# Attention steps ordered head pair by head pair, a second bias table, and four reordered places

### Which function is being tuned?

```python
h = rms_norm(x, g_pre)                      # x: 2048 x 1024
proj = h @ w_in                             # q, k, v, z of two attentions, merge gates
ya = chunked_relbias_attention(qa, ka, va, rel_bias) * silu(za)   # 8 heads of 64, 9 chunks of 64 keys
yb = sliding_window_gqa_sinks(qb, kb, vb, sinks) * silu(zb)       # 8 query, 2 key heads, 2 chunks
merged = gates[:, :, 0] * (ya @ w_branch_a) + gates[:, :, 1] * (yb @ w_branch_b)
out = x + rms_norm(merged @ w_out, g_post)

# chunked_relbias_attention: dist = query - key, clipped to +-256
scores = q @ k.T * HEAD_DIM ** -0.5 + rel_bias[:, dist]
p = softmax(where(valid, scores, -1e30))
```

### What does the change do?

The steps go head pair by head pair: step s is now head pair s // 2 of row tile s % 2. GpSimd no longer rewrites `bias`; `kept` holds the second tile's values for key tiles 1 and 3 from the start, and a step of the second tile makes two passes per head, over the key tiles 0, 2, 4 with `bias` and 1, 3 with `kept`, then takes the larger maximum.

Four places are reordered. The second z gate (tanh on ScalarE, product on VectorE) stands before the loop. In the last step the turned y of the step before is read ahead of the weight split. The column sums stand behind three of the six row tiles. The last three units of the output projection run row tile by row tile, with the tail following, and one operation fewer in the Newton step.

```diff
 pool (GpSimd)
-            for i, x in enumerate(MOVED):
-                pool.tensor_copy(kept[:, :, i, :], bias[:, :, x * P:x * P + P]).then_inc(bias_ready, 1)
+            pool.tensor_scalar(kept[:, :, 0, :], bias[:, :, P:2 * P], halo_mask[:, 2:3], None, ALU.add).then_inc(bias_ready, 1)
+            pool.tensor_copy(kept[:, :, 1, :], bias[:, :, 3 * P:4 * P]).then_inc(bias_ready, 1)
...
-            for hp in range(HP):
-                pool.wait_ge(scores_read, 2 * hp + 2)
...
-                o.then_inc(bias_moved, 1)
 act (ScalarE)
                 if u == U_Z[1][1]:
                     exps(0)
+                    z_half(1)
             for i in range(STEPS):
-                split_hi(U_G + 2 * i + 2)
-                if i == 0:
-                    z_half(1)
-                elif i % 2 == 0:
+                if i < STEPS - 1:
+                    split_hi(U_G + 2 * i + 2)
+                if i and i % 2 == 0:
                     gate_half(i // 2 - 1)
                 if i:
                     y_high(i - 1)
+                if i == STEPS - 1:
+                    split_hi(U_G + 2 * i + 2)
                 p_turned(i)
 dve (VectorE), softmax_args
-                t, hp = divmod(s, HP)
+                hp, t = divmod(s, TO)
...
                 if t:
-                    dve.wait_ge(bias_moved, hp + 1)
-                for j in range(2):
...
+                    for j in range(2):
+                        dve.tensor_tensor_reduce(a_tiles(pa[:, par, j, :])[:, 0::2, :], a_tiles(scores[j][:, SC_A:SC_A + A_KEYS])[:, 0::2, :],
+                                                 a_tiles(bias[:, 2 * hp + j, :])[:, 0::2, :], 1.0, -3e38,
+                                                 ALU.add, ALU.max, rmax[:, j:j + 1]).then_inc(part_max, 1)
+                        dve.tensor_tensor_reduce(a_tiles(pa[:, par, j, :])[:, 1::2, :], a_tiles(scores[j][:, SC_A:SC_A + A_KEYS])[:, 1::2, :],
+                                                 kept[:, 2 * hp + j, :, :], 1.0, -3e38,
+                                                 ALU.add, ALU.max, rmax[:, 4 + j:5 + j]).then_inc(scores_read, 1)
+                    dve.wait_ge(part_max, 2 * hp + 2)
+                    dve.wait_ge(scores_read, 2 * s + 2)
+                    dve.tensor_tensor(rmax[:, 0:2], rmax[:, 0:2], rmax[:, 4:6], ALU.max).then_inc(joint_max, 1)
+                    dve.wait_ge(joint_max, hp + 1)
 dve, before and in the loop of steps
                     softmax_args(0)
+                    z_gate(1)
             for i in range(STEPS):
-                split_lo(U_G + 2 * i + 2)
-                if i == 0:
-                    z_gate(1)
-                else:
+                if i < STEPS - 1:
+                    split_lo(U_G + 2 * i + 2)
+                if i:
                     y_low(i - 1)
+                if i == STEPS - 1:
+                    split_lo(U_G + 2 * i + 2)
                 inverse(i)
 dve, tail
-                refine(newton_o, 3 * t, r0[:, t:t + 1], var[:, t:t + 1], rstd_o[:, t:t + 1])
+                dve.scalar_tensor_tensor(out=square_v, in0=guess, scalar=v, in1=guess, op0=ALU.mult, op1=ALU.mult).then_inc(newton_o, 1)
...
+                dve.scalar_tensor_tensor(out=rstd_o[:, t:t + 1], in0=square_v, scalar=-3.0, in1=guess,
+                                         op0=ALU.add, op1=ALU.mult).then_inc(newton_o, 1)
 pe (TensorE), last quarter of the first projection
-                    if k == KT - 1:
-
-                        pe.wait_ge(diag_ready, TS)
...
                     for tile in range(TS):
+                        if k == KT - 1 and tile == TS // 2:
+
+                            pe.wait_ge(diag_ready, TS)
...
 pe, end of the output projection
             for t in range(TO):
-                pe.wait_ge(lo_ready, UNITS - 1)
-                out_part(UNITS - 2, t)
-                pe.wait_ge(lo_ready, UNITS)
-                out_part(UNITS - 1, t).then_inc(row_done, 1)
+                for u in range(UNITS - 3, UNITS):
+                    pe.wait_ge(lo_ready, u + 1)
+                    mm = out_part(u, t)
+                    if u != UNITS - 2:
+                        mm.then_inc(row_done, 1)
```

More of the change, by code:

```diff
@@ L159, in build_program @@
         nsink, _ = sb("nsink", [P, 2, HP])
-        rmax, _ = sb("rmax", [P, 4])
+        rmax, _ = sb("rmax", [P, 6])
         nmax, _ = sb("nmax", [P, 4])
@@ L205, in build_program @@
             sem("va_act"), sem("va_dve"), sem("vb_staged"), sem("vb_turned"), sem("vb_read")
-        bias_moved = sem("bias_moved")
         k_scaled, k_hi, k_done = sem("k_scaled"), sem("k_hi"), sem("k_done")
@@ L210, in build_program @@
         qk_done, biased_b, scores_read = sem("qk_done"), sem("biased_b"), sem("scores_read")
+        part_max, joint_max = sem("part_max"), sem("joint_max")
         nmax_a, max_b, nmax_b, sink_arg = sem("nmax_a"), sem("max_b"), sem("nmax_b"), sem("sink_arg")
@@ L222, in build_program @@
         tail_full, stored = sem("tail_full"), sem("stored")
-        def rows_done(h, t):
-            return (row_done, t + 1) if h else (unit_done, U_O + 6)
         BIAS_OPS = len(MOVED) + TH + 2
@@ L315, in _ @@
             pool.memset(bias[HD:P, :, 0:CHUNK], MASKED).then_inc(bias_ready, 1)
-            pool.wait_ge(bias_ready, BIAS_OPS)
-            for hp in range(HP):
-                pool.wait_ge(scores_read, 2 * hp + 2)
[L320 to L323, removed]
-                    else:
-                        o = pool.tensor_copy(moved, kept[:, 2 * hp:2 * hp + 2, i, :])
-                o.then_inc(bias_moved, 1)
             for t in range(TO):
@@ L414, in square @@
             def square(n):
-                h, t = divmod(n, TO)
-                act.wait_ge(*rows_done(h, t))
+                t, h = divmod(n, 2)
+                act.wait_ge(row_done, n + 1)
                 if n:
@@ L575, in z_gate, with a_tiles @@
                                              in1=ps[:, BANK_Z[br] + t, :], op0=ALU.add, op1=ALU.mult).then_inc(z_done, 1)
+            def a_tiles(cols):
+                return cols.rearrange("p (a n) -> p a n", n=P)
             def softmax_args(s):
-                t, hp = divmod(s, HP)
+                hp, t = divmod(s, TO)
                 par = s % 2
@@ L590, in softmax_args @@
                 if t:
-                    dve.wait_ge(bias_moved, hp + 1)
-                for j in range(2):
[L593 to L596, removed]
+                    for j in range(2):
[9 more added lines that the diff above has]
+                    dve.wait_ge(joint_max, hp + 1)
+                else:
+                    for j in range(2):
+                        dve.tensor_tensor_reduce(pa[:, par, j, :], scores[j][:, SC_A:SC_A + A_KEYS],
+                                                 bias[:, 2 * hp + j, :], 1.0, -3e38,
+                                                 ALU.add, ALU.max, rmax[:, j:j + 1]).then_inc(scores_read, 1)
+                    dve.wait_ge(scores_read, 2 * s + 2)
                 dve.tensor_scalar(nmax[:, 0:2], rmax[:, 0:2], -1.0, None, ALU.mult).then_inc(nmax_a, 1)
@@ L606, in inverse @@
             def inverse(s):
-                t, par = s // HP, s % 2
+                t = par = s % TO
                 dve.wait_ge(exp_sink, s + 1)
@@ L669, in weigh @@
             def weigh(h, t):
-                dve.wait_ge(out_sq, h * TO + t + 1)
-                dve.tensor_tensor(out_rows[:, t, h * HALF:h * HALF + HALF], ps[:, 2 * h + t, :],
-                                  gpost[:, h * HALF:h * HALF + HALF], ALU.mult).then_inc(weighed, 1)
+                dve.wait_ge(out_sq, 2 * t + h + 1)
+                dve.scalar_tensor_tensor(out=out_rows[:, t, h * HALF:h * HALF + HALF], in0=ps[:, 2 * h + t, :], scalar=-0.5,
+                                         in1=gpost[:, h * HALF:h * HALF + HALF], op0=ALU.mult, op1=ALU.mult).then_inc(weighed, 1)
             first_unit(0)
@@ L774, in _ @@
             for t in range(TO):
+                v, guess, square_v = var[:, t:t + 1], r0[:, t:t + 1], r1[:, t:t + 1]
                 weigh(0, t)
[L776 to L780, removed]
+                dve.tensor_scalar(ssq[:, 0, t:t + 1], ssq[:, 0, t:t + 1], 1.0 / D, 16 * EPS, ALU.mult, ALU.add).then_inc(sq_sum, 1)
+                dve.wait_ge(out_sq, 2 * t + 2)
+                dve.wait_ge(sq_sum, t + 1)
+                dve.scalar_tensor_tensor(out=v, in0=ssq[:, 1, t:t + 1], scalar=1.0 / D, in1=ssq[:, 0, t:t + 1],
                                          op0=ALU.mult, op1=ALU.add).then_inc(var_o, 1)
@@ L783, in _ @@
                 dve.wait_ge(pow_o, t + 1)
-                refine(newton_o, 3 * t, r0[:, t:t + 1], var[:, t:t + 1], rstd_o[:, t:t + 1])
-                dve.wait_ge(weighed, TO + t + 1)
+                dve.scalar_tensor_tensor(out=square_v, in0=guess, scalar=v, in1=guess, op0=ALU.mult, op1=ALU.mult).then_inc(newton_o, 1)
+                dve.wait_ge(newton_o, 2 * t + 1)
+                dve.scalar_tensor_tensor(out=rstd_o[:, t:t + 1], in0=square_v, scalar=-3.0, in1=guess,
```

(15 more changed lines are left out.)

### What did one profiled run look like?

The page is one execution under the profiler, slowest core; times in us unless marked ns, Lnnn a source line. Parts: engine busy times, 40 slices in busy tenths (PEclk is TensorE's granted clock), DMA queues, the critical chain, the costliest instruction groups (busy, mean ns, idle before and its releaser), DMA issues.

```text
span 276.8 us, 3880 instructions; the slowest of 8 cores (274.2 to 276.8 us)
## 1 busy us (share of the span) xinstructions
PE 263.8 (95%) x1519; PEld 230.8 (83%) x1519; DVE 175.5 (63%) x331; ACT 139.6 (50%) x236; POOL 25.5 (9%) x31
## 2 busy tenths in 40 slices
PE   6799999999999999999799999999999899999990
PEld 5688869888889999988698989989898788888880
DVE  1586056435457887977878567585775446778556
ACT  3374836153135766583665581844736434453530
POOL 2000010000000992001011010000000000000000
PEclk9999999999999999999999999999999999999998
DMA  6999986998569454555422223200006976552004
GB/s 135 298 337 328 354 269 166 168 170 210 233 177 355 152 170 168 191 173 212 138 89 76 100 78 130 78 0 2 0 0 215 305 295 232 171 153 76 2 0 152
DMA packets 13330, 45.39 MB, mean 164 GB/s; under 512 B 1520, under 2 KB 2544, under 8 KB 13184
## 3 DMA queue, kind: packets, MB, share of 16 engines
q1 hardware_dynamic: 11952, 39.33, 42.9%
q10 hardware_dynamic: 1360, 5.82, 9.3%
HBM read 44.07 MB, written 4.22 MB: 174 GB/s over the span
## 4 chain that ended last, share of the span: by engine, by line
PE 76%; DMA 9%; SPq 5%; DVE 4%; issue 2%; ACT 2%; POOL 1%; POOLq 0%; DVEq 0%; ACTq 0%
PE ps L795 20%; PE ps L796 20%; PE ps L797 20%; DMA x_sq<-x_rows 7%; PE ps L877 6%; DMA w_raw<-w 3%; PE ps L857 2%; PE ps L846 2%; PE ps L848 2%; SPq L241 2%; SPq L259 2%; DVE w_lo L513 1%; PE ps L885 1%; PE ps L869 1%; SPq L238 1%
## 5 line engine op out<-in xcount | busy, mean ns | idle before, releaser
L339 ACT ACTIVATE w_hi<-w_raw 128x1024 fp32r<-128x1024 f32 x57 | 60.3, 1060 | 61.2 <-PE ps L797 55.1
L513 DVE TENSOR_TENSOR w_lo<-w_raw,w_hi 128x1024 fp32r<-128x1024 f32 x57 | 70.5, 1246 | 19.9 <-ACT w_hi L339 19.5
L795 PE MATMUL ps<-w_hi,act_hi 128*128 128x512 f32 x170 | 69.0, 406 | 1.5 <-DVE act_lo L531 1.5
L797 PE MATMUL ps<-w_hi,act_lo 128*128 128x512 f32 x170 | 66.5, 391 | 0.0
L796 PE MATMUL ps<-w_lo,act_hi 128*128 128x512 f32 x170 | 66.2, 390 | 0.0
L796 PE MATMUL ps<-act_lo,w_hi 128*128 128x256 f32 (+2 forms) x144 | 44.8, 311 | 0.0
L795 PE MATMUL ps<-act_hi,w_hi 128*128 128x256 f32 (+2 forms) x144 | 44.7, 311 | 0.0
L797 PE MATMUL ps<-act_hi,w_lo 128*128 128x256 f32 (+2 forms) x144 | 44.6, 309 | 0.0
L795 PEld LDWEIGHTS ps<-w_hi,act_hi 128*128 128x128 f32 x170 | 32.0, 188 | 7.5 <-issue 1.9
L797 PEld LDWEIGHTS ps<-w_hi,act_lo 128*128 128x128 f32 x170 | 31.9, 188 | 7.0
L796 PEld LDWEIGHTS ps<-w_lo,act_hi 128*128 128x128 f32 x170 | 32.1, 189 | 5.7
(11 more groups left out here) (123 smaller groups left out, 344.8 us busy)
## 6 DMA issues: line engine op xcount, KB each, us to landing
w_raw<-w SPq DMA_DIRECT2D x57, 512.0 KB, 4.8
x_sq<-x_rows SPq DMA_DIRECT2D x6, 512.0 KB, 17.8
rel_rows<-rel_line ACTq DMA_DIRECT2D x1, 3072.0 KB, 24.6
xt_raw<-xt SPq DMA_DIRECT2D x7, 384.0 KB, 10.5
bias<-rel_rows ACTq DMA_DIRECT2D x1, 2560.0 KB, 13.6
x_rows<-x_rows SPq DMA_DIRECT2D x2, 512.0 KB, 5.9
out<-out_rows SPq DMA_DIRECT2D x4, 192.0 KB, 2.0
w_raw<-w SPq DMA_DIRECT2D x2, 256.0 KB, 5.0
```

Source lines behind the costliest of these rows:

```text
L339: act.activation(w_hi[:, u % SLOTS, :], w_raw[:, u % RAW_SLOTS, :], ACT.Copy).then_inc(hi_ready, 1)
L513: dve.tensor_tensor(w_lo[:, u % SLOTS, :], w_raw[:, u % RAW_SLOTS, :], as_f32(w_hi[:, u % SLOTS, :]), ALU.subtract).then_inc(lo_ready, 1)
L795: pe.matmul(out_ap, lh, rh, start=start, stop=False)
L797: return pe.matmul(out_ap, ll, rh, start=False, stop=stop)
```

### How long did it take before?

| what | value |
|---|---|
| time, median of 3 runs | 281.98 us (281.02 to 296.0) |
| time of the profiled execution | 278.89 us |
| its span, slowest core (all cores) | 276.8 us (274.2 to 276.8) |
| TensorE busy | 263.8 us, 95% |
| TensorE weight loads busy | 230.8 us, 83% |
| VectorE busy | 175.5 us, 63% |
| ScalarE busy | 139.6 us, 50% |
| GpSimd busy | 25.5 us, 9% |
| TensorE, VectorE busy from 148 to 160 us | 12.00, 8.24 us |
| TensorE, VectorE busy from 184 to 196 us | 12.00, 8.23 us |

### Did it help?

Change in run time: +0.6%.

| | before | after |
|---|---|---|
| median of 20 runs each | 280.38 us | 282.39 us |
| ratio, 95% interval | | 1.006 (1.0038 to 1.0082) |
| profiled execution: time, span of the slowest core | 278.89, 276.8 us | 283.64, 281.5 us |
| spans of the eight cores | 274.2 to 276.8 us | 273.3 to 281.5 us |
| mean granted clock of the eight cores | 0.992 to 0.997 | 0.974 to 0.997 |

The ratio leaves disturbed executions out, in which a die runs at a lower clock throughout; the medians of 20 hold them. The kernel became slower by 0.6%, while the fastest core of its profiled execution (273.3 us) was faster than any in that of the kernel before (274.2). What grew is the spread between the cores, in span and in the granted clock of TensorE.

A forecast was written before the change was run, and what follows sets the result against it. TensorE was taken to bound the kernel, busy 263.8 of 276.8 us, so only its waits could be won. Terms -0.5 - 0.7 - 0.2 + 0.4 = -1.0 us; forecast 281.0 us, range 278.5 to 283.5.

The forecast's parts named there:

- TensorE would come 1.5 us earlier and wait there: First attention step, value products: with the z gate finished early, TensorE arrives 1.5 us sooner and waits for VectorE's copy of turned weights.
- That this wait only gives the gain back: First attention step: the 1.5 us wait covered by the early z gate comes back ahead of the value products.
- 0.7 us more for VectorE in each second-tile step: Second tile's softmax, four steps: two reductions per head and a joint maximum take VectorE an estimated 0.7 us more each.
- the first step's products start 0.4 us later: First attention step: the longer softmax follows the late copy, so value products start at about 141.2 us, 0.4 us later.
- Later steps hid the longer softmax: Attention steps after the first: the longer softmax is hidden, since VectorE is busy only 8.2 of 12 us there.
- 0.5 us at the column sums: First projection: column sums placed behind three row tiles cover TensorE's wait for the diagonals, a gain of 0.5 us.
- 0.7 us at the seventh step's y: Reading the seventh step's turned y ahead of the weight split covers a TensorE wait, a gain of 0.7 us.
- 0.2 us in the tail: Tail: one of three Newton operations goes, a gain of 0.2 us with its gap.
- The strongest way to the other side: Longer softmax delays the value products' copy in all four steps, 3 us; with lost gains about 285 us.

### Why was the prediction wrong?

The kernel was forecast 1.0 us faster, and it became 0.6% slower; the time itself, 282.39 us, lies in the stated range. **The main cause is TensorE's clock in the first attention step.** Finishing the z gate before the loop moved a pause of TensorE of 1.5 us from ahead of the turns (its transposes of the softmax weights) to a place directly ahead of the 64-column value products, and during these the granted clock fell from 1.00 to 0.50 on six of eight cores in the profiled execution. The eight steps' scores then span 81.6 us on one core and 83.1 to 83.4 us on five, in place of 79.9: 1.7 or about 3.4 us lost. The time is that of the slowest core, so it is enough that some core falls; in each of the 16 executions that the ratio uses some core had a mean clock under 0.985, and in 8 of the kernel before none had. With the z gate alone put back into the loop the clock stayed at 1.00 in the step and the ratio to before was 0.996; with the gate kept early but VectorE's copy moved ahead, so that the pause was gone, it was 0.9906; with the early gate alone on the kernel before it was 1.0111. That the early gate's pause does it is shown by these three; what about its place does it is not. Moving the pause changed both sides of it: ahead of the moved pause TensorE ran six products of 512 columns behind a group of turns, ahead of the old one twelve behind scores; and behind the moved pause stand narrow products, behind the old one turns. No run separates the two.

- **"TensorE would come 1.5 us earlier and wait there": right.** The wait ahead of the value products measured 1.5 to 1.8 us on the eight cores; on one of them the wait was 1.50 us, with VectorE's copy of the turned weights ending at 138.18 us and the products beginning at 138.23.
- **That this wait only gives the gain back: this step failed.** The sum counted a pause as its own length, wherever it stands, and so set the moved one at nothing. Ahead of the turns, behind products of 512 columns, a pause of 1.3 to 1.6 us left the clock at 1.00 on all eight cores; ahead of the value products a pause of 1.5 to 1.8 us cost about 3.4 us more on five of eight cores and 1.7 on one. The sum had no term for the clock.
- **0.7 us more for VectorE in each second-tile step: too much.** From the first reduction to the negated maximum it took 2.03 us (134.80 to 136.83) in place of 1.60 (127.25 to 128.85), so 0.43 us. Nor did the first step's products start 0.4 us later: they began 17.3 to 17.5 us after the first score product, before 17.2 to 17.4, so about 0.1 us later. Later steps hid the longer softmax, as forecast: on the two cores that did not fall the eight steps' scores span 79.9 and 80.1 us, before 79.7 to 79.9.
- **The other gains, 0.5 us at the column sums, 0.7 us at the seventh step's y and 0.2 us in the tail: right in kind, not term by term.** The first two waits are gone from TensorE's list on all eight cores, but before they stood on four cores (0.2 to 1.1 us) and on three (0.2 to 0.7 us): the sum took both from the slowest core of one execution. From the variance to the last additions the tail took 1.27 us in place of 1.39, so 0.1 us where 0.2 was forecast. The row by row order of the last three units with the tail following it, which the sum set at nothing, gave more: the last variance stood 1.15 us behind the start of the last multiplication in place of 1.40. With all but the z gate the kernel was 0.4% faster than before, about 1.1 us of 279.4; that this is near the sum's 1.0 us is in part luck.
- **The strongest way to the other side was given as a late copy in all four second-tile steps.** It did not happen; TensorE waited for that copy once, in the first step.

The Trainium skill, "TensorE: Matmul & The Clock Gate", section "What's actually happening", says that a monitor sets the clock "based on how busy the PE has been recently", and of this monitor that its rate is either half or full. The traces agree on the two levels: inside the falls the windows show 0.50 and outside 1.00, and the values between are windows in which it changed. In the attention steps they show falls only behind a pause, but also that a pause alone is not enough: ahead of the turns one of the same length left the clock at 1.00.

### What carries over to other kernels?

A wait that a change moves has to be priced where it lands: look at what TensorE runs before and after it, and ask what the clock does there. Here a pause of 1.2 us directly ahead of 64-column products came with falls on three of eight cores, and one of 1.3 to 1.6 us ahead of the turns with none. Read the granted clock of all cores, not only of the slowest, since the time is the worst of eight. And when a wait moves on to another engine's list, reorder that list too: the same early gate was worth a gain once the copy stood ahead of the softmax arguments (0.9906 of the time before, against 0.996 with the gate left late).

### What was not expected of the hardware?

- The same pause on the same instructions lowers the clock on some cores and not on others: in the profiled execution on six of eight. Over 16 executions of the changed kernel 49 of 128 core records had a mean clock under 0.985; over 8 of the kernel before none of 64. What decides it on a core was not settled.
- TensorE counts as busy without a gap for 2.00 of 2.00 us in windows where the clock is at half, so busy time alone does not show it.
- The clock also fell at the start, before 16 us, on five cores of the changed kernel; core 1 had waited 4.6 us there for its first columns of x and began the scores at 125.8 us where the other cores of that execution began at 120.7 to 123.3. That code is unchanged, and with the z gate back in the loop three cores fell at the start while the kernel was faster than before, so it is not the cause of the measured difference. The recorded clock may miss such a start: on two cores of the kernel before the first six products of 512 columns took 2.90 us too, as long as on core 1 with its clock at 0.50, though 1.00 is recorded there; the other six took 1.6 to 1.9 us.
